# Chunked band attention on eight cores: the position bias enters the scores as a matmul, and the score banks are cut at 384 columns

**Trace summary.** How to read it: one execution, slowest core, us unless ns; L and a number is a source line. 1 busy time by engine, 2 the same in 40 slices (tenths; PEclk the granted TensorE clock), 3 DMA queues, 4 the chain that set the end, 5 groups by cost and what they waited for, 6 DMA issues and landing times.

```text
span 603.8 us, 8586 instructions; the slowest of 8 cores (601.7 to 603.8 us)
## 1 busy us (share of the span) xinstructions
PE 531.5 (88%) x3151; PEld 479.8 (79%) x3151; DVE 435.6 (72%) x705; ACT 331.9 (55%) x512; POOL 202.3 (34%) x295
## 2 busy tenths in 40 slices
PE   2675999796999969999879989969999999999991
PEld 2564987695878869888768978869999999999980
DVE  5966799977677386840377855569888888888847
ACT  4667899898487636611356652137565555555510
POOL 1432548747352160422033341012223332233202
PEclk9786999799899979999978999979999999999996
DMA  8802080000002424332012145086666555555301
GB/s 245 285 2 104 2 274 5 2 0 1 1 2 66 136 60 150 105 80 61 9 36 71 35 118 196 1 203 189 182 210 200 183 190 183 181 193 187 110 1 69
DMA packets 18512, 65.30 MB, mean 108 GB/s; under 512 B 2195, under 2 KB 2595, under 8 KB 18470
## 3 DMA queue, kind: packets, MB, share of 16 engines
q1 hardware_dynamic: 18470, 64.75, 34.7%
HBM read 63.69 MB, written 1.05 MB: 107 GB/s over the span
## 4 chain that ended last, share of the span: by engine, by line
PE 65%; DVE 13%; ACT 11%; issue 5%; POOL 3%; DMA 1%; SPq 0%; DVEq 0%; POOLq 0%; ACTq 0%
PE pair L192 15%; PE pair L193 15%; PE pair L194 15%; PE pair L1611 10%; PE pair L1564 5%; DVE xc L1036 2%; PE pair L1507 2%; ACT hT_hi L759 1%; DMA ident<-in_ident 1%; DVE neg_max L1238 1%; POOL state L630 1%; PE pair L1391 1%; DVE stats L988 1%; ACT state L811 1%; DVE stats L989 1%
## 5 line engine op out<-in xcount | busy, mean ns | idle before, releaser
L192 PE MATMUL pair<-h1T_hi,ffn_hi 128*128 128x258 f32 x352 | 101.0, 287 | 0.5 <-DVE h1T_lo L1285 0.5
L193 PE MATMUL pair<-h1T_lo,ffn_hi 128*128 128x258 f32 x352 | 100.4, 285 | 0.0
L194 PE MATMUL pair<-h1T_hi,ffn_lo 128*128 128x258 f32 x352 | 100.4, 285 | 0.0
L750 ACT ACTIVATE ffn_hi<-raw 128x1024 fp32r<-128x1024 f32 x66 | 69.8, 1060 | 54.3 <-PE pair L1611 31.4
L733 POOL TENSOR_SCALAR up<-up,cols 128x2 f32<-128x2 f32 x44 | 50.0, 1137 | 136.4 <-ACT up L957 136.4
L981 DVE TENSOR_TENSOR ffn_lo<-raw,ffn_hi 128x1024 fp32r<-128x1024 f32 x66 | 80.4, 1221 | 13.7 <-ACT ffn_hi L750 13.6
L192 PEld LDWEIGHTS pair<-h1T_hi,ffn_hi 128*128 128x128 f32 x352 | 67.7, 192 | 1.4 <-DVE h1T_lo L1285 0.6
L193 PEld LDWEIGHTS pair<-h1T_lo,ffn_hi 128*128 128x128 f32 x352 | 67.9, 193 | 0.9
L194 PEld LDWEIGHTS pair<-h1T_hi,ffn_lo 128*128 128x128 f32 x352 | 67.5, 192 | 0.0
L192 PE MATMUL pair<-hT_hi,wxl_hi 128*128 128x384 f32 (+2 forms) x160 | 59.4, 371 | 2.7 <-DVE hT_lo L1017 2.6
L193 PE MATMUL pair<-hT_lo,wxl_hi 128*128 128x384 f32 (+2 forms) x160 | 58.6, 366 | 0.0
(11 more groups left out here) (208 smaller groups left out, 1390.5 us busy)
## 6 DMA issues: line engine op xcount, KB each, us to landing
raw<-in_weights SPq DMA_DIRECT2D x95, 512.0 KB, 4.8
z<-in_x SPq DMA_DIRECT2D x16, 512.0 KB, 6.1
gain<-in_ln_g SPq DMA_DIRECT2D x2, 512.0 KB, 7.9
shift<-in_ln_b SPq DMA_DIRECT2D x2, 512.0 KB, 8.5
gain<-in_ln_in_g SPq DMA_DIRECT2D x1, 512.0 KB, 9.0
shift<-in_ln_in_b SPq DMA_DIRECT2D x1, 512.0 KB, 10.7
b_out<-in_b_out SPq DMA_DIRECT2D x1, 512.0 KB, 3.8
near_a<-in_near SPq DMA_DIRECT2D x1, 512.0 KB, 6.0
```

Of the source, the lines that this page charges most:

```text
L192: pe.matmul(out, w_hi, x_hi, start=start, stop=False)
L193: pe.matmul(out, w_hi, x_lo, start=False, stop=False)
L194: return pe.matmul(out, w_lo, x_hi, start=False, stop=stop)
L750: nc.scalar.activation(hi, raw[:, j % RAW_SLOTS, :], ACT.Copy, scale=weight_scale(j)).then_inc(w_hi_done, 1)
```

**Old kernel.**

| | us |
|---|---|
| time, median of 3 runs | 606.22 (605.51 to 606.82) |
| profiled execution, its own time | 605.59 |
| its span, slowest core (4) | 603.8 |
| spans of the eight cores | 601.7 to 603.8 |
| TensorE busy | 531.5 (88%) |
| VectorE busy | 435.6 (72%) |
| ScalarE busy | 331.9 (55%) |
| POOL busy | 202.3 (34%) |

**Reference program.**

```python
scores = jnp.einsum('bcqhd,bckhd->bhcqk', q, kb).astype(jnp.float32) * (HEAD_DIM ** -0.5)
dist = LEFT_CHUNKS * CHUNK + qi - km
idx = jnp.clip(dist, -(CHUNK - 1), MAX_REL) + (CHUNK - 1)
bias = rel_table[:, idx].astype(jnp.float32)
scores = scores + bias[None, :, None]
scores = jnp.where(valid[None, None, :, None, :], scores, NEG_INF)
p = jax.nn.softmax(scores, axis=-1).astype(v.dtype)
o = jnp.einsum('bhcqk,bckhd->bcqhd', p, vb)
```

**Patch.** The bias tables of a head (128 x 256) are split by POOL into a high and a low part, in two slots that heads use in turn. TensorE adds both parts to the scores by multiplying them with an identity matrix, in all units but unit 0, where VectorE still adds. The scores now stand in columns 128 to 767 of the bank pair, so that they are cut into 384 and 256 columns.

```diff
+S0 = P
+SPLIT = ((0, WIN - NEAR), (WIN - NEAR, WIN))
@@ POOL, once, early
+                    own.did(g.tensor_copy(ident_r[:, :], ident[:, :]))
@@ POOL, attention
+            def split_near(h):
+                if h < 2:
+                    pool.wait_ge(y_lru_lo, 1)
+                else:
+                    pool.wait_ge(scored, 2 * h - 1)
+                if h == 0:
+                    pool.wait_ge(near_ready, 3)
+                if h == HEADS - 1:
+                    pool.wait_ge(near_ready, 4)
+                own.did(g.tensor_copy(near_hi[:, h % 2, :], near[h]))
+                own.wait()
+                g.tensor_tensor(out=near_lo[:, h % 2, :], in0=near[h], in1=f32(near_hi[:, h % 2, :]),
+                                op=ALU.subtract).then_inc(near_split, 1)
...
+            split_near(0)
+            split_near(1)
             for u in range(ATT_STEPS + 1):
                 if 0 <= u - 1 < NU:
                     norm_probs(u - 1)
                 if u == 6:
                     tables((7,), near_c_in, 16)
+                h, odd = divmod(u + 1, 2)
+                if not odd and 2 <= h < HEADS:
+                    split_near(h)
@@ ScalarE
-                nc.scalar.activation(probs[0:r, u % 3, :], pair[u % 2][0:r, 0:WIN], ACT.Exp,
+                nc.scalar.activation(probs[0:r, u % 3, :], pair[u % 2][0:r, S0:S0 + WIN], ACT.Exp,
@@ VectorE, maximum(u)
-                sc = pair[u % 2][0:r, :]
+                sc = pair[u % 2][0:r, S0:S0 + WIN]
                 dve.wait_ge(scored, u + 1)
                 if u == 0:
                     dve.wait_ge(near_ready, 1)
-                    table = near_halo[0:HQ, :]
-                else:
-                    h, _ = ATT[u]
-                    dve.wait_ge(near_ready, 4 if h == HEADS - 1 else 3)
-                    table = near[h]
-                own.did(v.tensor_tensor(out=sc[:, WIN - NEAR:WIN], in0=sc[:, WIN - NEAR:WIN], in1=table,
-                                        op=ALU.add))
-                own.wait()
-                v.tensor_reduce(neg_max[0:r, u % 3, :], sc[:, 0:WIN], AX.X, ALU.max, negate=True
+                    own.did(v.tensor_tensor(out=sc[:, WIN - NEAR:WIN], in0=sc[:, WIN - NEAR:WIN],
+                                            in1=near_halo[0:HQ, :], op=ALU.add))
+                    own.wait()
+                v.tensor_reduce(neg_max[0:r, u % 3, :], sc, AX.X, ALU.max, negate=True
                                 ).then_inc(max_done, 1)
@@ TensorE, scores(u)
-                for lo, hi in ((0, 512), (512, WIN)):
+                sc = pair[u % 2][:, S0:S0 + WIN]
+                for lo, hi in SPLIT:
                     keys = slice(w * P + lo, w * P + hi)
-                    nc.tensor.matmul(pair[u % 2][:, lo:hi], mask_sel[:, kind, :], mask[:, keys], start=True,
-                                     stop=False)
+                    nc.tensor.matmul(sc[:, lo:hi], mask_sel[:, kind, :], mask[:, keys], start=True, stop=False)
+                if u:
+                    pe.wait_ge(near_split, h + 1)
+                    for table in (near_hi, near_lo):
+                        nc.tensor.matmul(sc[:, WIN - NEAR:WIN], ident_r[:, :], table[:, h % 2, :], start=False,
+                                         stop=False)
                 for n, (q, h) in enumerate(terms):
-                    for lo, hi in ((0, 512), (512, WIN)):
+                    for lo, hi in SPLIT:
                         keys = slice(w * P + lo, w * P + hi)
-                        last = nc.tensor.matmul(pair[u % 2][:, lo:hi], q, keys2[:, h, keys], start=False,
+                        last = nc.tensor.matmul(sc[:, lo:hi], q, keys2[:, h, keys], start=False,
                                                 stop=n == len(terms) - 1)
```

More of the change, by code:

```diff
@@ L250, in program @@
     near_c = m.at(R_LRU + 30336, "near_c", [NEAR])
+    near_hi = m.at(R_Z + ZP * 4 + 2 * HEADS * Q * 4, "near_hi", [2, NEAR], F32R)
+    near_lo = m.at(R_Z + ZP * 4 + 2 * HEADS * Q * 4 + 2 * NEAR * 4, "near_lo", [2, NEAR], F32R)
     near = [near_a[:, h, :] for h in range(4)] + [near_b[:, h, :] for h in range(3)] + [near_c[:, :]]
@@ L278, in program @@
     ident = m.little("ident", [P])
+    ident_r = m.little("ident_r", [P], F32R)
     cols = m.little("cols", [NCOLS])
@@ L348, in program @@
     (pool_const, soft_act, rates_ready, proj_done, proj_hi, proj_lo, mask_done, q_halo_done, res_row, carried, y_lru_done,
-     valid_done, near_ready, xc_in, recip_done, down_tile) = map(sem, (
+     valid_done, near_ready, near_split, xc_in, recip_done, down_tile) = map(sem, (
         "pool_const", "soft_act", "rates_ready", "proj_done", "proj_hi", "proj_lo", "mask_done", "q_halo_done", "res_row",
-        "carried", "y_lru_done", "valid_done", "near_ready", "xc_in", "recip_done", "down_tile"))
+        "carried", "y_lru_done", "valid_done", "near_ready", "near_split", "xc_in", "recip_done", "down_tile"))
     (scored, max_done, exp_done, normed, probs_turned, split_hi, split_lo, halo_copied, attended, out_hi,
@@ L661, in _ @@
                 if stage == "zero":
+                    pool.wait_ge(ident_in, 16)
+                    own.did(g.tensor_copy(ident_r[:, :], ident[:, :]))
                     pool.wait_ge(xl_done, UNITS)
```

**Outcome.** Change in run time: -0.55%.

| | before | after |
|---|---|---|
| time, median, measured side by side | 606.22 us (605.51 to 607.77) | 602.3 us (601.49 to 603.8) |
| ratio, 95% interval | | 0.9945 (0.9932 to 0.9958), that is -3.3 us (-4.1 to -2.5); the two medians alone differ by -3.9 us |
| spans of the eight cores | 601.7 to 603.8 | 597.6 to 601.0 |
| VectorE busy, slowest core | 435.6 | 428.2 |
| POOL busy, slowest core | 202.3 | 208.9 |

The spans of cores differ by some 2 us before the attention starts, so a stretch is best read on its own core. The table has the medians over the eight cores; each number is the difference of two starts in the timelines (the first mask matmul, the reductions that form the maxima, the first matmul of the output projection, the first of the feed-forward part, the end of the last TensorE instruction).

A forecast was written before the change was run, and what follows sets the result against it. The VectorE and ScalarE loop was taken to bound the attention until about 327 us, then TensorE. Terms -4 + 0.5 - 0.9 = -4.4 us, kept as -3.8 us, gave 602.4 us, range 599.8 to 605.6.

The forecast's parts named there:

- Units 1 to 9: First part of the attention, paced by VectorE and ScalarE: about nine units lose the bias addition, 9 x 0.45, some 4 us less.
- 0.6 us were held back: First part: TensorE takes over earlier, its clock sometimes low, so -3.8 us was kept instead of -4.4 us.
- The last seven units: Attention's later part, TensorE setting the pace: removed addition hidden, net +0.07 us per unit, some 0.5 us longer.
- a TensorE busy for 3.00 of 3.00 us: At 334 us, granted clock 1.00: read as TensorE bounding the attention from about 327 us to the last score.
- TensorE's bias matmuls: Two matmuls of 256 columns per unit add 0.24 us; added columns cost double where the first part's clock is low.
- Unit 0: First unit, 17 pairs on a full TensorE with VectorE waiting: about 0.9 us shorter.
- POOL: Mostly idle in the attention; its split, some 1.3 us per head (a guess), fits between its normalisations.
- The strongest way to the other side: POOL's split delays normalisation and transposes, bias matmuls at half clock: 16 x 0.3 us, about 607.5 us; slower by over 0.2%: 0.10.

**Why the total was right, and which of its terms were not.**

Here step n runs from the start of VectorE's maximum of unit n-1 to that of unit n. Steps 4, 6, 8 and 10 also prepare an output weight on ScalarE and VectorE; a step without other work is called bare.

The forecast was 602.4 us and the kernel took 602.3 us. The main cause is the one that was named: VectorE's addition of the bias lay in the loop reciprocal, addition, maximum, exponential, and taking it out shortened every bare step of that loop from 2.32 to 1.84 us. With the addition alone put back, the matmuls still in place, units 1 to 9 took 27.46 us again instead of 25.02 us, and the kernel came out level with the one before (ratio 0.9993, 0.9973 to 1.0013). That the total fits to 0.1 us is luck, though. Measured side by side the gain is 3.3 us (2.5 to 4.1), the forecast was 3.8 us; and two steps of the argument failed, and what they got wrong largely cancelled out. Against forecasts of -3.4 us for units 1 to 9 (with 0.6 us held back), +0.5 for the last seven units and -0.9 for unit 0, the traces have -2.88, -0.42 and -0.78 us, and +0.42 us behind them that no term named.

**Units 1 to 9: forecast some 4 us less (nine times 0.45), of which 0.6 us were held back because TensorE would take over earlier; measured 2.88 us less.** This term was mis-sized. The count was wrong, not the 0.45: the bare steps 1, 2, 3, 5, 7 and 9 together gave 2.72 us, and step 4 gave 0.64 us. But steps 6 and 8 became 0.11 and 0.40 us longer. That TensorE would take over where its clock is low was foreseen, and it did. TensorE's share on core 4 in the kernel after, steps 6, 7 and 8 (length, busy of TensorE first, granted clock third from the end): it is busy throughout, and in step 6 at a granted clock of 0.62.

```profile
308.26:312.81 4.55, 4.55 (x26) 4.55 (x26) 2.85 (x6) 2.42 (x4) 2.16 (x5) 0.62 0.12 48
312.81:314.78 1.97, 1.97 (x19) 1.97 (x17) 1.66 (x6) 1.48 (x3) 1.73 (x3) 1.00 0.49 154
314.78:320.21 5.43, 5.43 (x47) 5.43 (x46) 3.32 (x7) 3.45 (x6) 2.28 (x6) 1.00 0.10 41
```

These three steps took 11.93 us (medians), 11.45 without the two bias matmuls per unit, and 11.47 with the addition put back, when the clock stayed at 1.00. What ends last in steps 6 and 8 is another chain: VectorE's low part of the probabilities, TensorE's transposes, ScalarE's high part, and only then the exponential. How much of it is the chain's own length and how much the half clock, no run separates; the same five transposes took 1.00 us in step 6 here and 0.74 us before. In step 8 the transposes started at 315.41 us, right behind TensorE's own value matmuls. Step 6 shows the chain. ScalarE and VectorE in the kernel after (core 4): the maximum that began at 308.26 is ready at 309.07, but the exponential starts at 309.74, right behind the high part, for which ScalarE had idled 0.99 us until the transposes were done.

```profile
308.26 0.81 DVE L1260 TENSOR_REDUCE neg_max<-pair 128x1 f32<-128x640 f32 x1
...
309.14 0.70 ACT L943 ACTIVATE probsT_hi<-pair 128x640 fp32r<-128x640 f32 x1 [0.99 <-PE pair L1544]
...
309.74 0.79 ACT L930 ACTIVATE probs<-pair,neg_max 128x640 f32<-128x640 f32 x1
```

The same step before: the maximum is ready at 312.83 and the exponential starts at 312.87, with the high part just done, so the two chains ended together there.

```profile
312.01 0.82 DVE L1238 TENSOR_REDUCE neg_max<-pair 128x1 f32<-128x640 f32 x1
312.16 0.70 ACT L916 ACTIVATE probsT_hi<-pair 128x640 fp32r<-128x640 f32 x1 [0.73 <-PE pair L1517]
...
312.87 0.79 ACT L903 ACTIVATE probs<-pair,neg_max 128x640 f32<-128x640 f32 x1
```

The view of waits has it for the whole stretch from the first to the tenth maximum. In the kernel after, ScalarE waits 7.8 us for the maximum and VectorE 2.5 us for the high part; before, it was 10.8 and (between 298 and 326 us) 0.8 us:

```profile
ACT probs L930 <- DVE neg_max L1260: 7.8, 5, 3.3
...
DVE probsT_lo L1277 <- ACT probsT_hi L943: 2.5, 3, 1.3
```

**The last seven units: forecast to be paced by TensorE and so 0.5 us longer, measured 0.42 us shorter.** The step that failed is the reading of a TensorE busy for 3.00 of 3.00 us as the engine that sets the pace. Cutting the score matmuls at 384 columns, with nothing else changed, took about 0.12 us of TensorE's pace from every unit, and the bare steps 11 and 15 (2.32 us) and the steps 10, 12 and 16 (5.16 and 3.05 us) stayed within 0.01 us; putting two matmuls more on top (with the addition back in VectorE) left them there as well. So before the change these steps too were paced by the loop, with the 0.43 us addition in it. (Step 14 was not: 3.54 us before and 3.71 us with two matmuls more. Step 13 was 2.33 us before and 2.32 us with the two matmuls, but 3.21 us with the cut alone, at a lower clock.) In the kernel after, TensorE does pace some of them: in steps 15 and 16 it is busy 5.35 of 5.35 us, and without the two bias matmuls per unit these steps take 4.89 instead of 5.36 us, which is their price of 4 x 0.115 us. There the gain and the price cancel (5.37 us before, 5.36 us after). The stretch came out shorter because the bare steps 11, 13 and 15 lost the addition (0.46, 0.33 and 0.46 us shorter), while steps 14 and 16 became 0.60 and 0.45 us longer.

**TensorE's bias matmuls: forecast to double in price at low clock. They did in step 6, but in sum they cost next to nothing.** In step 6 they start 0.21 us apart, at the granted clock of 0.62, instead of 0.115 us. Left out, they made the stretch from the first score to TensorE's last matmul 0.15 us shorter, where their pace adds up to 3.7 us. That is a difference of two larger sums. They cost 0.46 us in units 1 to 9, 0.25 us in step 14, 0.47 us in steps 15 and 16, and 0.24 us behind the last maximum. Where TensorE waits they fill its idle time, and in one place they give time back, 1.28 us in step 13: without them TensorE was busy 0.38 of 1.86 us between the maxima of units 10 and 11, its granted clock then was 0.60 over the next 2.96 us, and the step after took 3.28 instead of 2.00 us. With them it was busy 0.85 of 1.85 us and the clock stayed at 1.00. The Trainium skill, Perfetto Trace Analysis, section Matmul Optimizations, says that the matmul engine scales its power with utilization and that matmuls should come back to back; these rows agree (granted clock 0.60 after the emptier step, 1.00 after the fuller one).

**Unit 0: forecast 0.9 us less, measured 0.78 us.** Right in kind: TensorE was full and VectorE waited for it. The pair of 384 and 256 columns took 0.30 us rather than the estimated 0.285 us. The Trainium skill, TensorE: Matmul & The Clock Gate, section Back-to-back issue gap, gives N / 2.4 GHz plus 2.5 ns between starts at the full clock, for matmuls taken by themselves and not in a stream with a weight load each, as they come here. As an estimate by that formula 256 columns take 0.109 us, near the measured 0.115; the pair takes 0.27 us, and the measured 0.30 us decides.

**POOL: forecast to fit between its normalisations. Right.** A split takes 1.2 us (1.3 us was the guess), and leaving six of the eight out changed neither stretch by more than 0.01 us.

**What came back later: in no term of the forecast.** Between the last maximum and the output projection 0.42 us were given back (9.84 us for 9.42). Without the bias matmuls the same stretch took 9.60 us, so 0.24 us of the 0.42 are theirs; with them and the addition put back it took 9.42 us. The other 0.18 us come with the shorter loop: the last reduction starts earlier against the transposes and value products that are still to come, and these are no shorter. That reason is read from the traces only; no run tests it.

The strongest way to the other side was a split ahead of a normalisation and bias matmuls at half the clock, 16 x 0.3 us, given as 607.5 us. (The product is 4.8 us; on top of 602.4 us that is 607.2, on top of the time before 611.0.) The first part did not occur: without six splits nothing changed. The second did in step 6, and the bias matmuls cost 0.46 us in all of units 1 to 9.

**What to carry to other kernels.**

An engine shown busy all the time need not be the one that sets the pace: look whether the step length equals the sum of a loop over the other engines, and whether it is the same for steps with more and with less of that engine's work. When an instruction is taken out of a loop, count it only for the steps in which no second chain ends within its length, since that chain takes over (here the six bare steps of nine gave 2.72 us, near the full 0.48 us each, and one more gave 0.64 us; the other two, with TensorE busy throughout and in one of them at a granted clock of 0.62, became 0.51 us longer together). Work put into TensorE's idle time can be free or better, and work taken out can cost more than it gave, when the hole it leaves is followed by half the clock.

**What the runs showed of the hardware.**

Less work on TensorE made a stretch longer. Cutting the score matmuls at 384 instead of 512 columns, and nothing else, took about 0.12 us per unit off TensorE, and the seven units behind the ninth became 1.25 us longer. Step 13 alone gave 0.88 us of that, behind a fall of the granted clock from 1.00 to 0.58 in step 12 behind a hole of 2.04 us. Two more matmuls per unit in those holes took 1.08 us of it back.

A hole alone does not foretell the fall. In step 5 TensorE was busy 0.62 of 2.32 us in the kernel before and 0.63 of 2.33 us with this cut alone; the idle times that ended there were 2.40 and 2.63 us long, and the granted clock in step 6 was 0.61 in the first and 1.00 in the second. What decides it no run shows.

When the clock falls and comes back matters, not only whether it does. Before the feed-forward part TensorE idles in both kernels shown here (busy 1.88 or 1.84 of 6.00 us) and then its clock is at half for a time. With the addition back on VectorE and the bias matmuls multiplying zeros, it fell some 2.5 us earlier against the same work on cores 0, 3, 4 and 5, was back at 1.00 some 2.5 us earlier, and more of its low time lay in the idle hole: the feed-forward part took 189.96 to 190.00 instead of 191.0 us. On core 2 it fell some 1.5 us later than on these, and the part took 190.61 us. On core 1 it fell as early but stayed low for some 3 us longer, and the part took 191.47 us. The profile of core 4 with the addition put back, with the feed-forward part starting at 399.2 us:

```profile
391.00:397.00 6.00, 1.84 (x9) 1.16 (x7) 3.49 (x5) 0.00 (x0) 1.59 (x2) 0.86 0.38 66
397.00:399.20 2.20, 1.02 (x9) 0.94 (x9) 0.81 (x2) 0.47 (x2) 0.00 (x0) 0.50 0.92 143
399.20:405.20 6.00, 6.00 (x39) 6.00 (x40) 3.99 (x5) 3.04 (x4) 0.27 (x1) 0.76 0.89 271
```

The kernel before, on core 4, where it starts at 399.2 us too:

```profile
391.00:397.00 6.00, 1.88 (x9) 1.20 (x7) 3.45 (x5) 0.00 (x0) 1.59 (x2) 1.00 0.50 81
397.00:399.20 2.20, 0.98 (x8) 0.90 (x8) 0.85 (x2) 0.45 (x2) 0.00 (x0) 0.68 0.87 153
399.20:405.20 6.00, 6.00 (x30) 6.00 (x31) 3.50 (x3) 2.95 (x4) 0.00 (x0) 0.55 0.88 250
```

A clock of 0.76 against 0.55 over the same six busy microseconds is 1.26 us of full-speed work. Why it fell earlier there is open: TensorE's work in the rows ahead of it is the same but for 0.04 us, and the last matmul with that kernel's zeros lies over 30 us before.
